# Low halves of the activations in the four up projections: from GpSimd to VectorE, behind each product

## What was changed

The subtraction that makes `al` is issued by VectorE directly after the product, and waits there for ScalarE's rounding. GpSimd has nothing left in these four stages. VectorE's wait for `act_lo` before it writes `tmp` again is left out, since it made `al` itself; ScalarE's wait for it in the convolution stages stays.

```diff
         if pos % 2 == 0:
-            dve.wait_ge(k.sem["act_lo"], e.before("act_lo", pair, i))
             dve.tensor_tensor(k.tmp[2 * pair][:], k.ps[:, pos, :], k.rs[:], ALU.mult
                               ).then_inc(k.sem["gate_scaled"], 1)
...
             dve.tensor_tensor(k.tmp[2 * pair][:], k.tmp[2 * pair + 1][:], k.sq[pair][:], ALU.mult
                               ).then_inc(k.sem["product"], 1)
+            self.product_low(dve, i, pair)
...
-    def gpsimd(self, pool):
+    def product_low(self, dve, i, pair):
+
         k, e = self.k, self.e
-        with pool.Fori(0, self.ROUNDS) as i:
-            for pos in range(4):
-                if pos % 2 == 1:
-                    pair = pos // 2
-                    pool.wait_ge(k.sem["act_hi"], e.at("act_hi", pair, i))
-                    pool.tensor_tensor(k.al[:, 2 * i + pair, :], k.tmp[2 * pair][:],
-                                       k.ah[:, 2 * i + pair, :].bitcast(F32), ALU.subtract
-                                       ).then_inc(k.sem["act_lo"], 1)
+        dve.wait_ge(k.sem["act_hi"], e.at("act_hi", pair, i))
+        dve.tensor_tensor(k.al[:, 2 * i + pair, :], k.tmp[2 * pair][:], k.ah[:, 2 * i + pair, :].bitcast(F32),
+                          ALU.subtract).then_inc(k.sem["act_lo"], 1)
```

## What the kernel has to compute

```python
def swiglu(x, w_gate, w_up, w_down):
    return (jax.nn.silu(x @ w_gate) * (x @ w_up)) @ w_down

def conv_gated_ffn(h, w_in, conv_w, conv_b, w_out):
    s = h.shape[1]
    u = h @ w_in
    u_pad = jnp.pad(u, ((0, 0), (CONV_WIDTH - 1, 0), (0, 0)))
    c = conv_b
    for j in range(CONV_WIDTH):
        c = c + u_pad[:, j:j + s, :] * conv_w[j]
    a, g = jnp.split(c, 2, axis=-1)
    return (jax.nn.silu(g) * a) @ w_out
```

## Baseline

| what | value |
| --- | --- |
| time, median of 3 | 3034.0 us (3031.18 to 3034.1) |
| the profiled execution's own time | 3033.86 us |
| its span | 3032.1 us |
| TensorE (PE) busy | 2904.3 us, 96% |
| VectorE (DVE) busy | 1805.8 us, 60% |
| ScalarE (ACT) busy | 903.8 us, 30% |
| GpSimd (POOL) busy | 332.8 us, 11% |
| chain that ended last | PE 86%, DVE 7%, ACT 3%, POOL 1% |
| `al` of the SwiGLU stages, L861, POOL | 44 times, 1307 ns each |
| `al` of the convolution stages, L1115, POOL | 44 times, 1483 ns each |
| `w_lo` of weights, L300, DVE | 386 times, 1304 ns each |

### One profiled run, no edit

One profiled execution on the slowest core, in us unless ns is written; L12 is line 12 of the kernel. 1 busy time (PEld: TensorE's weight loads), 2 busy tenths in 40 slices (PEclk: granted clock), 3 DMA queues, 4 the chain that ended last, 5 costly groups with the idle time before them and its releaser, 6 DMA issues.

```text
span 3032.1 us, 36555 instructions
## 1 busy us (share of the span) xinstructions
PE 2904.3 (96%) x12802; PEld 2212.8 (73%) x12802; DVE 1805.8 (60%) x2766; ACT 903.8 (30%) x1606; POOL 332.8 (11%) x237
## 2 busy tenths in 40 slices
PE   8999989998998999998999899999889999999999
PEld 6777857776676888865766688887657768688887
DVE  6775356885445555357466677746755554677646
ACT  2111023343433111033255333302355540333202
POOL 1111023332140111001000111100000000111100
PEclk9999999998999999999999999999999999999999
DMA  4335322121122223322221222332211102222332
GB/s 151 107 109 123 103 73 79 63 70 56 43 83 66 94 96 94 96 68 86 87 75 62 74 92 94 96 95 81 93 42 35 35 29 91 77 97 95 99 92 96
DMA packets 78549, 249.86 MB, mean 82 GB/s; under 512 B 8840, under 2 KB 15368, under 8 KB 78440
## 3 DMA queue, kind: packets, MB, share of 16 engines
q1 hardware_dynamic: 65232, 229.74, 23.2%
q10 hardware_dynamic: 13208, 18.71, 2.4%
HBM read 238.32 MB, written 9.96 MB: 82 GB/s over the span
## 4 chain that ended last, share of the span: by engine, by line
PE 86%; DVE 7%; ACT 3%; issue 2%; POOL 1%; DMA 0%; ACTq 0%; SPq 0%; DVEq 0%; POOLq 0%
PE ps L317 24%; PE ps L318 24%; PE ps L319 24%; PE ps L3396 1%; PE ps L3441 1%; PE ps L3417 1%; PE ps L3418 1%; PE ps L2913 1%; PE ps L917 1%; DVE w_lo L300 1%; DVE tmp L495 1%; PE ps L2189 1%; PE ps L2898 1%; PE ps L1556 1%; PE ps L2168 1%
## 5 line engine op out<-in xcount | busy, mean ns | idle before, releaser
L317 PE MATMUL ps<-xh,w_hi 128*128 128x512 f32 x2152 | 881.8, 410 | 45.6 <-DVE xl L487 12.2
L318 PE MATMUL ps<-xl,w_hi 128*128 128x512 f32 x2152 | 855.4, 397 | 0.0
L319 PE MATMUL ps<-xh,w_lo 128*128 128x512 f32 x2152 | 854.5, 397 | 0.0
L291 DVE CAST w_hi<-raw 128x1024 fp32r<-128x1024 f32 (+1 forms) x438 | 302.2, 690 | 738.3 <-PE ps L319 704.4
L317 PEld LDWEIGHTS ps<-xh,w_hi 128*128 128x128 f32 x2152 | 407.0, 189 | 192.7 <-issue 54.0
L300 DVE TENSOR_TENSOR w_lo<-raw,w_hi 128x1024 fp32r<-128x1024 f32 (+1 forms) x386 | 503.3, 1304 | 28.5
L318 PEld LDWEIGHTS ps<-xl,w_hi 128*128 128x128 f32 x2152 | 407.6, 189 | 98.5 <-issue 7.2
L319 PEld LDWEIGHTS ps<-xh,w_lo 128*128 128x128 f32 x2152 | 406.7, 189 | 99.8
L317 PE MATMUL ps<-ah,w_hi 128*128 128x512 f32 x704 | 278.1, 395 | 0.0
L318 PE MATMUL ps<-al,w_hi 128*128 128x512 f32 x704 | 278.1, 395 | 0.0
L319 PE MATMUL ps<-ah,w_lo 128*128 128x512 f32 x704 | 278.1, 395 | 0.0
(11 more groups left out here) (431 smaller groups left out, 3732.4 us busy)
## 6 DMA issues: line engine op xcount, KB each, us to landing
raw<-in_ffn_up SPq DMA_DIRECT2D x90, 512.0 KB, 3.2
raw<-in_conv_up SPq DMA_DIRECT2D x88, 512.0 KB, 3.2
raw<-in_ffn_down SPq DMA_DIRECT2D x32, 512.0 KB, 3.6
raw<-in_conv_down SPq DMA_DIRECT2D x32, 512.0 KB, 3.6
raw<-in_merge SPq DMA_DIRECT2D x24, 512.0 KB, 3.2
raw<-in_ple_gate SPq DMA_DIRECT2D x24, 512.0 KB, 3.2
raw<-in_diff SPq DMA_DIRECT2D x24, 512.0 KB, 3.3
raw<-in_mla SPq DMA_DIRECT2D x20, 512.0 KB, 3.2
```

The lines of the kernel that those rows point to most:

```text
L291: dve.tensor_copy(self.w_hi[s][:, 0:n], self.raw[r][:, 0:n]).then_inc(self.sem["slot_hi"], 1)
L317: pe.matmul(out, wh, xh, start=start, stop=False)
L318: pe.matmul(out, wh, xl, start=False, stop=False)
L319: return pe.matmul(out, wl, xh, start=False, stop=stop)
```

## Expected

The prediction took TensorE to bound the kernel where the change acts; VectorE's 1.67 us of added path, 0.89 us of it returned in convolution stages, would not reach TensorE, so the time stays 3034 us, range 3029 to 3040.

## Timing with the edit

Change in run time: +0.18%.

The changed kernel takes 3038.93 us (median of 20 runs, 3034.7 to 3043.88), the kernel before 3033.6 us (20 runs, 3030.83 to 3036.73). The ratio is 1.0018 with a 95% interval of 1.0012 to 1.0024: slower by some 5.3 us. The profiled execution took 3043.14 us, 4.2 us above the median, at a span of 3041.3 us.

What follows compares the result with a forecast made beforehand.

Steps and rivals of the forecast that it cites:

- No change at 3034 us: Whole kernel: forecast time 3034 us, range 3029 to 3040; chances faster 0.06, same 0.82, slower 0.12.
- the two things that could come too late: VectorE's added work costs only if a split weight or a bias selection reaches TensorE too late; both judged in time.
- VectorE's own path grows by 1.67 us: Convolution stages, from product's end to subtraction's end: 0.15 + 0.63 + 0.20 + 0.69 = 1.67 us.
- the next rounding is 1.05 us later: Convolution stages: the rounding after the moved subtraction, at 2760.86 before, starts 1.05 us later.
- the faster weight subtraction gives 0.89 back: Convolution stages: weight subtraction takes 1.22 us with GpSimd idle, not 2.11 us, returning 0.89 us.
- nothing reaches TensorE: Convolution stages: split weight ready about 0.16 us later, near 2763.9; TensorE wants it near 2766.4.
- it just holds: First feed-forward stage, eight bias rounds: last selection ends at 84.68, wanted near 84.87, so no loss.
- if all four had to wait: Same bias rounds, all four TensorE products waiting for the last selection: 0.45 us a round, 3.6 us in all.
- The other SwiGLU rounds have more room: SwiGLU rounds other than the eight bias rounds: more time before TensorE needs VectorE's work; no loss priced.
- The strongest way to be slower: Eight bias rounds: the whole 1.67 us reaches TensorE, 13 us, giving 3047 us; slower in general had chance 0.12.

## Afterwards

### Why the prediction was wrong

The main cause: in the first up projection VectorE has other work behind the product that TensorE waits for, and the low half (the subtraction that makes `al`), with its wait for ScalarE's rounding, was put ahead of it. In eight rounds this is the bias selections (0.43 us each, 3.45 us in all), in the first round the split of the next weight panel (1.39 us). With the low half moved behind that work in both places, and all 88 subtractions still on VectorE, the kernel took 3032.22 us against 3033.53 of the kernel before; with the low halves of the first up projection alone back on GpSimd, 3033.43 us.

- *No change at 3034 us, range 3029 to 3040.* Measured: slower, 3038.93 us, ratio 1.0018 (1.0012 to 1.0024). The time lies in the range, the forecast of no change was wrong. The prediction had named the two things that could come too late, a split weight and a bias selection; each did, in one place, and it had judged both to be in time.
- *VectorE's own path grows by 1.67 us from the product's end to the next work: 0.15 to ScalarE's rounding, 0.63 for it, 0.20 of wait, 0.69 for the subtraction.* Right. In the bias round the selections began 0.61 us after the product's start before and 2.23 after, 1.62 us later.
- *In the convolution stages the next rounding is 1.05 us later, the faster weight subtraction gives 0.89 back, and nothing reaches TensorE.* Right: 0.93 us later, 0.88 us back, and TensorE busy for 240 of 240 us, with its lateness the same to 0.01 us from one end of the stage to the other. The Trainium skill, "SBUF — State Buffer", section "Who interferes with whom", states that a VectorE instruction with two SBUF inputs contends with a GpSimd instruction that reads SBUF, for a port pair that one of them holds as an exclusive lock. The trace agrees to within 0.16 us: before, GpSimd's subtraction ran from 2750.02 to 2751.51, and the weight subtraction that began at 2750.47 ended 1.07 us after it; undisturbed it takes 1.23 us.
- *In the bias rounds TensorE's four products begin at 84.23 and last 0.85 us, so the last selection is wanted near 84.87 and it just holds.* This is the step that failed. It spread the four products evenly over the group's 0.85 us, one after the other. They run side by side: before, all eight weight loads went within 0.16 us, and each of the eight passes is recorded with 0.49 to 0.51 us, too long to follow one another in 0.85. So the last selection is wanted at the group's start. After, it ended 0.41 us behind the group's start, and the group took 0.44 us longer. The prediction priced this case itself ("if all four had to wait", 0.45 us a round, 3.6 us in all; measured 0.43 on the mean and 3.45) and took the other one. The Trainium skill, "TensorEngine Tiling (Array Packing)", section "Key Properties", states that different tiles can load weights and multiply in parallel; each product here is 32 columns wide, and the trace agrees with the 0.16 us.
- *The other SwiGLU rounds have more room.* Wrong for one, the first round of the first up projection, which is unrolled ahead of the loop: a second step that failed, priced at nothing. TensorE was already waiting 0.54 us there for the next weight split, which stands behind the product on VectorE; the wait went to 1.93 us. Moving the low half behind that split brought it back to 0.55 us.
- *The strongest way to be slower: the whole 1.67 us reaches TensorE in all eight rounds, 13 us.* The place was right, the size was not: 1.2 us of it a round went into time in hand, since before the change the last selection had ended at 83.02 and TensorE's group began at 84.23; 0.43 us a round got through.

What stays open: 4.84 us of the loss are located in the trace, 5.3 us were measured with an interval of about 3.6 to 7.3. The rest may be half clock behind the longer wait, which followed it in one of the two profiled executions that had the wait; that the wait brings it on is not shown.

### What to carry to other kernels

Before moving work onto an engine that is 60% busy, look at what stands right behind it in that engine's order and when its reader wants it; free time on the engine pays only if it lies before that deadline. The remedy is order: issue the moved work, with its wait for another engine, behind whatever the bottleneck engine waits for, and look at prologue rounds on their own, since they may already be waiting. For a group of instructions that can run side by side, take the deadline of the last input as the start of the group, not its end.

### What the runs showed of the hardware

Matrix products of 32 columns each, for four different column groups, start together: eight weight loads go within 0.16 us. One late input, by 0.41 us, held the next full-width product back by 0.44 us.

The same wait of 1.93 us on TensorE was followed by a spell of half clock in one execution (a mean granted clock of 0.61 from 42 to 46 us, matmuls 0.43 us apart) and by full clock in another (1.00, 0.23 us apart). The two executions are of kernels with the same order of work up to there. The spell cost 1.4 us, as much again as the 1.39 us that the wait grew by, so a single profile can overstate such a wait by a factor of two.

Taking GpSimd's subtraction away shortened the weight subtraction beside it from 2.11 to 1.23 us, so VectorE did more in less time: 160.10 us of 220 busy before, 154.90 us after, with 19 instructions more.
